# Third attention: wider panels beside the window steps, and other PSUM banks for them

**Profile.** How to read it: one execution, slowest core, us unless ns; L and a number is a source line. 1 busy time by engine, 2 the same in 40 slices (tenths; PEclk the granted TensorE clock), 3 DMA queues, 4 the chain that set the end, 5 groups by cost and what they waited for, 6 DMA issues and landing times. The chain is left out here.

```text
span 2058.2 us, 28280 instructions
## 1 busy us (share of the span) xinstructions
PE 1978.0 (96%) x11261; PEld 1715.4 (83%) x11261; DVE 1660.1 (81%) x2113; ACT 1304.0 (63%) x1943; POOL 0.2 (0%) x4
## 2 busy tenths in 40 slices
PE   9879999988999999999999999989999999999999
PEld 8768788877878888888888888879988789989997
DVE  6876898677779989998999899978755666767884
ACT  3644544366678878877878787866565646536662
POOL 0000000000000000000000000000000000000000
PEclk8988999999999999999999999999999999999999
DMA  8525799741259999998999899945423443334553
GB/s 339 220 102 185 264 367 348 269 149 42 103 218 377 361 338 363 370 360 335 366 359 368 329 366 363 363 183 189 160 103 105 162 168 139 125 106 148 188 185 109
DMA packets 70810, 498.78 MB, mean 242 GB/s; under 512 B 8080, under 2 KB 8336, under 8 KB 11408
## 3 DMA queue, kind: packets, MB, share of 16 engines
q1 hardware_dynamic: 69952, 494.28, 64.8%
q10 hardware_dynamic: 720, 2.62, 0.3%
HBM read 495.82 MB, written 1.05 MB: 241 GB/s over the span
## 5 line engine op out<-in xcount | busy, mean ns | idle before, releaser
L352 DVE TENSOR_TENSOR wlo<-ring,whi 128x1024 fp32r<-128x1024 f32 (+1 forms) x845 | 1014.8, 1215 | 227.8 <-ACT whi L400 205.8
L400 ACT ACTIVATE whi<-ring 128x1024 fp32r<-128x1024 f32 (+1 forms) x845 | 884.9, 1054 | 461.8 <-PE ps L244 380.9
L244 PE MATMUL ps<-whi,hT 128*128 128x256 f32 (+2 forms) x944 | 315.8, 335 | 9.1 <-DVE wlo L352 3.9
L244 PE MATMUL ps<-whi,hTl 128*128 128x256 f32 (+2 forms) x944 | 310.4, 329 | 0.0
L244 PE MATMUL ps<-wlo,hT 128*128 128x256 f32 (+2 forms) x944 | 310.3, 329 | 0.0
L244 PE MATMUL ps<-whi,xg 128*128 128x512 f32 (+1 forms) x768 | 289.3, 377 | 1.3 <-DVE wlo L352 1.1
L244 PE MATMUL ps<-whi,xgl 128*128 128x512 f32 (+1 forms) x768 | 285.8, 372 | 0.0
L244 PE MATMUL ps<-wlo,xg 128*128 128x512 f32 (+1 forms) x768 | 285.4, 372 | 0.0
L244 PE MATMUL ps<-whi,hf 128*128 128x512 f32 x528 | 208.3, 394 | 2.5 <-DVE ffn_w L299 1.6
L244 PEld LDWEIGHTS ps<-whi,hT 128*128 128x128 f32 x944 | 181.2, 192 | 31.8 <-DVE wlo L352 7.7
L244 PE MATMUL ps<-wlo,hf 128*128 128x512 f32 x528 | 205.6, 389 | 0.0
(11 more groups left out here) (298 smaller groups left out, 2626.6 us busy)
## 6 DMA issues: line engine op xcount, KB each, us to landing
ring<-in_wstream SPq DMA_DIRECT2D x454, 1024.0 KB, 5.0
work<-in_wstream SPq DMA_DIRECT2D x8, 1024.0 KB, 14.7
ring<-in_wstream SPq DMA_DIRECT2D x4, 832.0 KB, 14.6
modrow<-in_gates ACTq DMA_DIRECT2D x3, 512.0 KB, 6.9
ring<-in_wstream SPq DMA_DIRECT2D x6, 256.0 KB, 2.6
cst<-in_cst SPq DMA_DIRECT2D x1, 1028.0 KB, 25.5
x<-in_x SPq DMA_DIRECT2D x1, 1024.0 KB, 10.6
work<-in_bias ACTq DMA_DIRECT2D x2, 512.0 KB, 4.9
```

The lines of the kernel that those rows point to most:

```text
L244: i = self.e.matmul(out, lhsT, rhs, start=start, stop=stop, skip_group_check=True)
L352: i = self.e.tensor_tensor(K.wlo[:, q % NS, 0:cols], src, hi.bitcast(F32), ALU.subtract)
L400: i = self.e.activation(K.whi[:, q % NS, 0:cols], K.ring[:, m % RING, at:at + cols], ACT.Copy)
```

**Timings so far.**

- median of 3 runs: 2059.24 us (2057.15 to 2065.93)
- profiled execution: 2060.05 us, span 2058.2 us
- PE busy: 1978.0 us, 96%
- DVE busy: 1660.1 us, 81%
- ACT busy: 1304.0 us, 63%
- mean HBM rate: 242 GB/s
- steps of the third attention: about 1676.7 to 1812 us of the span

**Computes.**

```
for gi in range(3):                       # windows 128, 512, 2048; dilations 1, 4, 16
    q, k = rms_norm(q[gi]), rms_norm(k[gi])         # 8 heads of 64
    scores = q @ k.T * 64 ** -0.5, masked           # fp32
    p = exp(scores - max);  o[gi] = (p / sum p) @ v;  lse[gi] = max + log(sum p)
o = sum over gi of softmax(lse)[gi] * o[gi]
```

**Modification.** The six units of 256 columns of groups one and two (`qkv1`, `qkv2`) become three panels of 512 columns. A new function `pe_halves` computes a panel into banks 6 and 7, one for each row half, in the same two places of a step as the two units before (a half is two chunks, four of the eight blocks of the contraction). Both banks are taken ahead of the first half and given back behind the second. ACT copies a panel with two instructions, behind its second half: in steps 0 and 3 amid the exponentials, else behind them and ahead of the second pair of splits. Values go to the first bank of the step's own scores (`value_bank`), and turned q to `other` and `other + 1`. The gate's projections (`ga`) keep 256 columns, in banks 6 and 7. Splits, loads and bytes are the same in number.

```
-            p += narrow(f"qkv{g}", w, (0,), c + 512 * g, c + 512 * g + 512)
+            p += panels(f"qkv{g}", w, (0,), KT, c + 512 * g, c + 512 * g + 512)
...
-def pe_values(K, pe, s, x, job):
+def pe_values(K, pe, s, x, job, bank=6):
     i, h0, n = job["i"], job["h0"], job["n"]
-    pe.take(6)
+    pe.take(bank)
...
-    pe.given(6, (K.dve, (s, x, "o")))
+    pe.given(bank, (K.dve, (s, x, "o")))
...
     for h in range(n):
+        if h == n // 2 and amid is not None:
+            amid()
         a.act(p[:, h, :], p[:, h, :], ACT.Exp, bias=K.nm3[:, which, i, h0 + h:h0 + h + 1],
...
+def pe_halves(K, pe, key, u0, u1, banks):
+
+    for u in range(u0, u1):
+        pair = banks[u // 2]
+        if u % 2 == 0:
+            for b in pair:
+                pe.take(b)
+        k = 4 * (u % 2)
+        for q in K.parts[key][2 * u:2 * u + 2]:
+            q, hi, lo, blocks = pe.chunk()
+            for j in range(len(blocks)):
+                o = slice(512 * j, 512 * j + 512)
+                for i, b in enumerate(pair):
+                    pe.mm3(K.ps[b][:, :], hrows(K)(k, i), (hi[:, o], lo[:, o]), k == 0, k == KT - 1,
+                           done=("w", q) if i and j == len(blocks) - 1 else None)
+                k += 1
+        if u % 2:
+            for i, b in enumerate(pair):
+                pe.given(b, (K.act, (key, "rows", u // 2, i)))
+
+def act_panel(K, a, key, u, banks, dsts):
+
+    a.wait_ge(K.pe, ("w", K.parts[key][2 * u + 1]))
+    for i, b in enumerate(banks[u // 2]):
+        a.act(dsts[u // 2][:, i, :], K.ps[b][:, :], ACT.Copy, key=(key, "rows", u // 2, i), own=False)
...
 def beside(x):
     key, u0, u1 = BESIDE.get(x, ("ga", 4, 4))
+    return key, u0, u1, [6, 7] if key == "ga" else [(6, 7)] * 3
...
 def turn_banks(x):
     other = 2 * ((x + 1) % 2)
-    return key, u0, u1, [{u0: other}.get(u, 7) for u in range(u1)]
-    return ((2 * ((x + 1) % 2) + 1, 7), (4, 5))
+    return ((other, other + 1), (4, 5))
+
+def value_bank(x):
+
+    return 2 * (x % 2)
...
-            act_project(K, a, key, u0, u0 + 1, banks, dsts, fn)
+            if key == "ga":
+                act_project(K, a, key, u0, u0 + 1, banks, [K.gs], fn)
+            else:
+                ahead(u0)
+                amid = panel
             u0 += 1
...
-        act_project(K, a, key, u0, u1, banks, dsts, fn)
+        if key == "ga":
+            act_project(K, a, key, u0, u1, banks, [K.gs], fn)
+        else:
+            ahead(u0)
+            if amid is None:
+                panel()
+                ahead(u1 - 1)
```

More of the change, by code:

```diff
@@ L1168, in pe_values, with dve_values @@
             q = h * (i + 1) + kb
-            pe.mm(K.ps[6][:, h * 64:h * 64 + 64], weights_turned(K, job, x % 2)[:, q * 128:q * 128 + 128], job["v"](h0 + h, kb), kb == 0, kb == i,
+            pe.mm(K.ps[bank][:, h * 64:h * 64 + 64], weights_turned(K, job, x % 2)[:, q * 128:q * 128 + 128], job["v"](h0 + h, kb), kb == 0, kb == i,
                   done=(s, x, "out") if h == n - 1 and kb == i else None)
-    pe.given(6, (K.dve, (s, x, "o")))
-def dve_values(K, v, s, x, job, weight=None):
+    pe.given(bank, (K.dve, (s, x, "o")))
+def dve_values(K, v, s, x, job, weight=None, bank=6):
     i, h0, n, which = job["i"], job["h0"], job["n"], job["which"]
-    src = K.ps[6][:, 0:n * 64].rearrange("p (h d) -> p h d", h=n)
+    src = K.ps[bank][:, 0:n * 64].rearrange("p (h d) -> p h d", h=n)
     c = job["c0"] + h0 * 64
@@ L1203, in dve_softmax, with act_softmax @@
     v.red(K.nm3[:, which, i, h0:h0 + n], p, ALU.max, key=(s, x, "max"), negate=True)
-def act_softmax(K, a, s, x, job):
+def act_softmax(K, a, s, x, job, amid=None):
     i, h0, n, which = job["i"], job["h0"], job["n"], job["which"]
@@ L2615, in beside, with turn_banks @@
     key, u0, u1 = BESIDE.get(x, ("ga", 4, 4))
+    return key, u0, u1, [6, 7] if key == "ga" else [(6, 7)] * 3
+def turn_banks(x):
     other = 2 * ((x + 1) % 2)
-    return key, u0, u1, [{u0: other}.get(u, 7) for u in range(u1)]
-def turn_banks(x):
-    return ((2 * ((x + 1) % 2) + 1, 7), (4, 5))
+    return ((other, other + 1), (4, 5))
+def value_bank(x):
+    return 2 * (x % 2)
 def pe_windows(K, pe):
@@ L2634, in pe_windows @@
                 pe_turn(K, pe, s, lambda j, i: rows[c][:, i, 128 * j:128 * j + 128], 4, "T", banks=turn_banks(x)[c])
-            pe_project(K, pe, key, u0, u0 + 1, banks)
+            (pe_project if key == "ga" else pe_halves)(K, pe, key, u0, u0 + 1, banks)
             u0 += 1
@@ L2640, in pe_windows @@
         if x < 9:
-            pe_project(K, pe, key, u0, u1, banks)
+            (pe_project if key == "ga" else pe_halves)(K, pe, key, u0, u1, banks)
         if 1 <= x <= len(js):
@@ L2644, in pe_windows @@
         if x >= 2:
-            pe_values(K, pe, "win", x - 2, js[x - 2])
+            pe_values(K, pe, "win", x - 2, js[x - 2], value_bank(x))
     pe_project(K, pe, key, u0, u1, banks)
@@ L2652, in act_windows, with ahead, panel @@
         key, u0, u1, banks = beside(x)
-        dsts = [K.gs] if key == "ga" else (K.rows0, K.rows1)[int(key[-1]) % 2]
         fn = ACT.Sigmoid if x == STEPS - 1 else ACT.Copy
-        if x % 3 == 0 and x < len(js):
-            act_project(K, a, key, u0, u0 + 1, banks, dsts, fn)
+        amid = None
+        def ahead(u):
+            q = K.parts[key][2 * u + 1]
+            a.split_to(min(q + 1 + NS, K.fence(q)))
+        def panel():
+            act_panel(K, a, key, u1 - 1, banks, (K.rows0, K.rows1)[int(key[-1]) % 2])
+        if x % 3 == 0 and x < len(js):
+            if key == "ga":
[3 more added lines that the diff above has]
+                amid = panel
             u0 += 1
         if x < len(js):
-            act_softmax(K, a, "win", x, js[x])
+            act_softmax(K, a, "win", x, js[x], amid)
         if x == 8:
@@ L2715, in dve_windows @@
         if x >= 2:
-            dve_values(K, v, "win", x - 2, js[x - 2], wt if x >= 9 else None)
+            dve_values(K, v, "win", x - 2, js[x - 2], wt if x >= 9 else None, value_bank(x))
         if x in (1, 4):
```

**Forecast.** PE, busy 96% of the span, was taken as the bound. 5.2 + 2.0 - 1.3 + 5.8 + 2.0 + 1.1 = 14.8 us on the median 2059.24 gave 2074.0 us; range 2067 to 2081.

**Outcome.** Change in run time: +0.65%.

The changed kernel takes 2076.87 us (median of 5 runs, 2076.18 to 2078.09), against 2059.24 us before (median of 5 runs as well): a ratio of 1.0065, with a 95% interval of 1.0045 to 1.0084. It is slower by about 0.65%. The profiled execution took 2076.47 us with a span of 2074.7 us, 16.5 us longer than before.

A forecast was written before the change was run, and what follows sets the result against it.

The forecast's parts named there:

- The wait of step 3: Turn of q needs bank 0, waits for DVE's copy of job 0's values: PE idles 7.5 us, starts 5.2 us later.
- the clock: Half clock for 4 us after each long PE wait, steps 3 and 6: 2.0 us lost each, bounds 0 and 5.1.
- the turn of step 0: Turned q's first four transposes need bank 2 alone, freed 0.7 us earlier by DVE's first product: 0.4 us saved.
- The wait of step 6: PE's turn waits for DVE's copy of values from bank 2 at step 5's end: 5.8 us later, wait about 7.
- costs nothing: Rival: clock stays up or DVE's stretch hides its fall; 10.8 us slower, 2070 us; chance 0.14.
- ten us each: Rival: clock stays at half for ten us after each long wait; 21 us slower, 2080 us; chance 0.17.
- Step 6: Values of job 4 use bank 0, so PE waits until DVE has read the scores there: 1.1 us.
- The matmuls: Wide matmuls start 0.227 us apart against 0.240 for a narrow pair: 0.32 us saved per half panel, 3.8 for twelve.
- they follow PE: DVE and ACT have room; ACT's longest waits for another engine's buffers are for PE's chunks.
- Costed at nothing: Panel's banks free when asked (0 to 0.3 us); PE covers late ACT splits, otherwise up to 1.4 us a step.

The follow-up runs named there:

- the version that fills the waits: Changed kernel plus 15 and 12 idle PE matmuls ahead of the turns of q in steps 3 and 6: 2074.08 us, again 2070.05 us (ratio 1.0036).
- the version without the waits: Changed kernel, values of steps 2, 5, 6 in other banks, some ACT and DVE work moved earlier: 2059.26 us (ratio 0.9990), again 2056.56 us (0.9960).

**Why the prediction was right, and where a step of it missed.**

- **Total.** 2074.0 was predicted, 2076.87 measured, inside the range. The medians differ by 17.6 us and the profiled executions by 16.4, since the one before was 0.8 us over its median and the other 0.4 below. From the first DVE product of the steps to the last values the profiled executions differ by 14.9 us, with 14.8 predicted. 1.1 us more had gathered ahead of that product, in code that is the same in both, and 0.5 us behind the last values; why is not known. That the 14.9 comes within 0.1 us of the sum is in part luck. The wait of step 3 was 0.4 us longer and the clock cost 0.5 us more than forecast; against that, 0.3 us were won at the end, and another 0.3 us where the turn of k in step 3 had waited before (its row is 2.25 us in the earlier trace rows, against 1.92 in the earlier trace rows). Neither of these two was in the sum.
- **The wait of step 3.** 5.2 us later was predicted, 5.6 measured: from the first projection to the turn 48.0 us instead of 41.9, with 0.5 us of that from the earlier start of the turn of step 0 (predicted 0.4). The 0.4 us more lie in DVE's chain of step 1: its copy of turned weights came 31.98 us behind the first product instead of 31.33.
- **The wait of step 6.** From the end of step 4's panel to the turn 23.6 us were predicted, against 17.8 before; counted from PE's next instruction (1758.05 to 1781.69, and 1750.60 to 1768.58 before) it is 23.6 against 18.0. That is 5.7 us later, where 5.8 was predicted.
- **The clock.** 2.0 us for each wait was the estimate; against the version that fills the waits it was 2.3 and 2.2 us in one execution, 2.8 and 2.4 in another. Half the clock lasted about 5 us behind the first wait, nearer to the 3.5 us than to the ten us of the two rows it was taken from the earlier trace rows. The rivals "costs nothing" and "ten us each" fell.
- **Step 6.** 1.1 us predicted; from the scores to the values it is 3.07 us instead of 2.02. The repair that I expected from another bank did not work: that bank is wanted too.
- **The matmuls.** Wide ones start 0.227 us apart, as in the earlier trace rows. A panel between the scores and the turn of weights (steps 1, 2, 4, 5) took 11.50 us from the first start to the last and takes 10.79, and with the longer last matmul counted it saves 0.6 us for two halves, 0.32 for one being predicted. By the figure of the Trainium skill (TensorE: Matmul & The Clock Gate, Back-to-back issue gap) an estimate is 0.12 us for two halves; the trace of this kernel speaks for the sum by rows.
- **ACT's waits.** The longest single one is for PE's chunks, but "they follow PE" was only half of it. In the same stretch ACT waited longer in sum, 20.4 us, for the maxima that DVE finds ahead of the exponentials, and the version without the waits used such a wait:

```profile
ACT wb L384 <- DVE nm L313: 20.4, 6, 3.9
```

- **The step that missed** is "Costed at nothing". The late splits were to be covered because their chunks are needed two chunks later. That is right for the chunks. But ACT's copy of turned weights is queued behind those splits, and the turn of k waits for its bank. In the changed kernel the long wait hides it; once that is gone it shows, with 0.94 and 0.93 us, and in step 3 it comes behind a wait of 1.66 us and the clock falls (1.4 us, the estimate above). The first asking of banks 6 and 7 in step 1 also costs 0.16 us, inside the bounds given (0 to 0.3). The end of the steps was no copy of before either: its waits of 1.79 and 1.13 us became one of 3.46, since the values of jobs 6 and 7 now have different banks, and this won 0.3 us that the sum did not have.

**What to carry to other kernels.**

A bank has two costs: who writes it next, and where in its reader's program the freeing copy stands. Ahead of moving an output to another bank, find the next `take` of that bank and follow the reader's queue up to its copy; here 5 us of work stood ahead of it, and nobody had cared as long as the bank was not wanted. A saving on the busiest engine is only kept if the engines that feed it at the next joint arrive earlier too; here 3.8 us on PE became a gain, of 2.9 us in the stage, after ACT's and DVE's work had been moved into their own idle stretches.

**What the runs showed of the hardware.**

A wait of 7.5 us cost 2.3 or 2.8 us more than its own length, one of 6.1 us 2.2 or 2.4 us, through the clock, and the same program with the same waits had the clock fall once more in step 7 in one of two profiled executions. Of the shorter waits some were followed by a low clock and some were not. One of 2.94 us was followed by 16 transposes in 3.31 us, and one of 1.66 us with another of 0.94 us 1.1 us later by eight in 1.97 us, at a granted clock of 0.50. One of 1.54 us left 16 transposes at 1.94 us, and one of 0.25 us with another of 0.93 us left eight at 1.09 us. One fp32 `matmul` of the program with 256 columns appears as two records of 0.215 us each.
